# Depthwise convolution of a decoder trunk: full 128x128 matrices or four 64x64 tiles

### What does this kernel compute?

```
h = rms_norm(x, mix_norm_g[l])
a, gl, u_pool, g_conv, g_pool = split(h @ w_in[l])
yc = a * sigmoid(gl)                                   # (B,S,512)
yc = causal_dwconv(yc, conv_dw_w[l]) + conv_dw_b[l]    # 31 taps, each channel for itself
yc = silu(layer_norm(yc, conv_ln_g[l], conv_ln_b[l])) @ w_conv_out[l]
zp = multiscale_pool(u_pool)                           # trailing means over 2, 4, 8, 16
yp = einsum("bsgc,gcd->bsgd", zp, w_pool_grp[l]) * pool_scale[l]
x = x + (sigmoid(g_conv) * yc + sigmoid(g_pool) * yp) @ w_out[l]
x = x + cross_attention(rms_norm(x), mem)              # 4 heads, 256 memory tokens
up = causal_dwconv(rms_norm(x) @ w_up[l], ffn_dw_w[l]) # 3 taps
x = x + (gelu(gate) * val) @ w_down[l]
```

### What was edited?

Sixteen groups of 32 channels become eight pairs. A CV tile now holds 16 channels by four phases on partitions 0 to 63 and 16 others on 64 to 127, and each step of a pair is four matmuls of 64x64: half i of the partitions of tile j goes to half j of the partitions of PSUM bank i. The bank then holds the same 32 channels as before, so that evictions, statistics and LayerNorm stay. VectorE builds the weights of a pair in one operation as large as one group's before. A GLU chunk is copied in eight transfers of 16 channels instead of four of 32. The scheduler learns "joint" writers, so that the transfers into the halves of a tile don't wait for each other.

```diff
 def prep_taps(inp):
-    out = np.zeros((2, NG, 32, 4, NTAP, 4), np.float32)
+    out = np.zeros((2, NPAIR, 2, 2, 16, 4, NTAP, 4), np.float32)
...
-    out[:, 0:128] = (p[:, None] // 4) == (p[None, :] // 4)
+    out[:, 0:64] = ((p[:, None] % 64) // 4) == (np.arange(64)[None, :] // 4)
...
-    def add(self, eng, fn, reads=(), writes=(), dma_sem=None):
+    def add(self, eng, fn, reads=(), writes=(), dma_sem=None, joint=None):
...
             def to_phases(c):
-                for r in range(4):
-                    g = 4 * c + r
-                    src = GLU[c].ap[32 * r:32 * r + 32, :]
-                    dst = CV[g].ap[:, 8:264]
+                for r in range(8):
+                    a, i, j = 2 * c + r // 4, r // 2 % 2, r % 2
+                    src = GLU[c].ap[16 * r:16 * r + 16, :]
+                    slot = CV[2 * a + j]
+                    dst = slot.ap[64 * i:64 * i + 64, 8:264]
...
             def do_taps(g):
                 tw = TW0[g] if g < 3 else TWR.next()
-                o_ap = tw.ap.rearrange("p (m i j) -> p m i j", m=NTAP, j=4)
+                o_ap = tw.ap.rearrange("p (m i j) -> p m i j", m=2 * NTAP, j=4)
...
-            def conv_group(g):
-                tw = tws.pop(g)
-                ps = P.next()
+            def conv_pair(a):
+                tw = tws.pop(a)
+                pss = [P.next(), P.next()]
                 for m in range(NTAP):
-                    MM(ps.v(0, 256), tw.v(m * 128, (m + 1) * 128), CV[g].v(8 - m, 264 - m), m == 0, m == NTAP - 1)
...
+                    for i in range(2):
+                        for j in range(2):
+                            w = tw.v((j * NTAP + m) * 64, (j * NTAP + m + 1) * 64)
+                            x_ = CV[2 * a + j].v(8 - m, 264 - m)
+                            o_ap = pss[i].ap[64 * j:64 * j + 64, 0:256]
+                            w_ap = w.ap[64 * i:64 * i + 64, :]
+                            x_ap = x_.ap[64 * i:64 * i + 64, :]
+                            S.add("pe", lambda h, o=o_ap, w_=w_ap, x=x_ap, m=m: h.matmul(o, lhsT=w_, rhs=x, start=m == 0, stop=m == NTAP - 1),
+                                  reads=w.keys + x_.keys, writes=pss[i].v().keys)
...
             for u in range(4):
                 do_up(u)
-                for g in ((0,), (1, 2), (3, 4), (5,))[u]:
-                    conv_group(g)
+                if u < 3:
+                    conv_pair(u)
             for q in range(5):
-                for g in (6 + 2 * q, 7 + 2 * q):
-                    conv_group(g)
+                conv_pair(3 + q)
                 done.add(q)
                 gate_half(q)
```

More of the change, by code:

```diff
@@ L26 @@
 TWG = NTAP * 4
+NPAIR = 8
+TWP = 2 * TWG
 def block_table():
@@ L123, in prep_taps @@
 def prep_taps(inp):
-    out = np.zeros((2, NG, 32, 4, NTAP, 4), np.float32)
+    out = np.zeros((2, NPAIR, 2, 2, 16, 4, NTAP, 4), np.float32)
     for l in range(2):
-        w = inp["conv_dw_w"][l].reshape(31, NG, 32)
+        w = inp["conv_dw_w"][l].reshape(31, NPAIR, 2, 2, 16).transpose(0, 1, 3, 2, 4)
         for j in range(4):
@@ L131, in prep_taps @@
                     if 0 <= lag <= 30:
-                        out[l, :, :, j, m, jo] = w[30 - lag]
-    return np.ascontiguousarray(out.transpose(2, 3, 0, 1, 4, 5).reshape(128, 2 * NG * TWG))
+                        out[l, :, :, :, :, j, m, jo] = w[30 - lag]
+    return np.ascontiguousarray(out.transpose(3, 4, 5, 0, 1, 2, 6, 7).reshape(128, 2 * NPAIR * TWP))
 def prep_masks():
     p = np.arange(128)
-    out = np.empty((128, 256), np.float32)
-    out[:, 0:128] = (p[:, None] // 4) == (p[None, :] // 4)
-    out[:, 128:256] = ((p[:, None] % 4) == (p[None, :] % 4)) / 512.0
+    out = np.empty((128, 192), np.float32)
+    out[:, 0:64] = ((p[:, None] % 64) // 4) == (np.arange(64)[None, :] // 4)
+    out[:, 64:192] = ((p[:, None] % 4) == (p[None, :] % 4)) / 512.0
     return out
@@ L148, in __init__ @@
         self.dma_sems = {}
-    def add(self, eng, fn, reads=(), writes=(), dma_sem=None):
+    def add(self, eng, fn, reads=(), writes=(), dma_sem=None, joint=None):
         deps = set()
+        first = {}
         for k in reads:
@@ L154, in add @@
             if t is not None:
-                deps.add(t)
+                deps.update(t[1])
         for k in writes:
             t = self.last_w.get(k)
+            rs = self.readers.get(k)
+            before = set(rs.values()) if rs else set()
             if t is not None:
[L159 to L162, removed]
+                if joint is not None and t[0] == joint:
+                    before |= t[2]
+                else:
+                    before.update(t[1])
+            first[k] = before
+            deps |= before
         idx = len(self.ops[eng])
@@ L174, in add @@
         for k in writes:
-            self.last_w[k] = tok
+            t = self.last_w.get(k)
+            if joint is not None and t is not None and t[0] == joint:
+                self.last_w[k] = (joint, t[1] + [tok], t[2] | first[k])
+            else:
+                self.last_w[k] = (joint, [tok], first[k])
             self.readers[k] = {}
@@ L290, in build_nc @@
     vecs = nc.dram_tensor("vecs", [128, NV], F32, kind="ExternalInput").ap()
-    taps = nc.dram_tensor("taps", [128, 2 * NG * TWG], F32, kind="ExternalInput").ap()
-    masks = nc.dram_tensor("masks", [128, 256], F32, kind="ExternalInput").ap()
+    taps = nc.dram_tensor("taps", [128, 2 * NPAIR * TWP], F32, kind="ExternalInput").ap()
+    masks = nc.dram_tensor("masks", [128, 192], F32, kind="ExternalInput").ap()
     yT = nc.dram_tensor("yT", [nseq, D, TT_], F32, kind="ExternalOutput").ap()
@@ L309, in build_nc @@
         ONES1t = sb("ONES1", 128, BF16)
-        TAPt = sb("TAP", 2 * NG * TWG, BF16)
-        MASKt = sb("MASK", 256, BF16)
+        TAPt = sb("TAP", 2 * NPAIR * TWP, BF16)
+        MASKt = sb("MASK", 192, BF16)
         INVCt = sb("INVC", 16, F32)
@@ L337, in build_nc @@
         TAP = whole(TAPt, "TAP", 2)
-        MASK = Buf(MASKt[:, 0:128], "MASK", 2)
-        ONESP = Buf(MASKt[:, 128:256], "MASK", 2, 256)
+        MASK = Buf(MASKt[:, 0:64], "MASK", 2)
+        ONESP = Buf(MASKt[:, 64:192], "MASK", 2, 128)
         INVC = whole(INVCt, "INVC", 4)
@@ L746, in mixer @@
             tws = {}
+            phase_tag = ("cv", now["b"], hf, l)
             def ev_a(c):
@@ L753, in to_phases @@
             def to_phases(c):
-                for r in range(4):
-                    g = 4 * c + r
-                    src = GLU[c].ap[32 * r:32 * r + 32, :]
-                    dst = CV[g].ap[:, 8:264]
+                for r in range(8):
[3 more added lines that the diff above has]
+                    dst = slot.ap[64 * i:64 * i + 64, 8:264]
                     S.add("sp", lambda h, src=src, dst=dst: h.dma_start(out=dst, in_=src),
-                          reads=GLU[c].v().keys, writes=CV[g].v(8, 264).keys, dma_sem="cv%d" % g)
+                          reads=GLU[c].v().keys, writes=slot.v(8, 264).keys, dma_sem="cv%d_%d" % (i, 2 * a + j), joint=phase_tag)
             def ev_gl(c):
@@ L780, in do_taps @@
                 tw = TW0[g] if g < 3 else TWR.next()
-                o_ap = tw.ap.rearrange("p (m i j) -> p m i j", m=NTAP, j=4)
-                m_ap = MASK.ap.rearrange("p (i j) -> p i j", j=4).unsqueeze(1).to_broadcast([128, NTAP, 32, 4])
-                tv = TAP.v((l * NG + g) * TWG, (l * NG + g + 1) * TWG)
-                w_ap = tv.ap.rearrange("p (m j) -> p m j", j=4).unsqueeze(2).to_broadcast([128, NTAP, 32, 4])
+                o_ap = tw.ap.rearrange("p (m i j) -> p m i j", m=2 * NTAP, j=4)
+                m_ap = MASK.ap.rearrange("p (i j) -> p i j", j=4).unsqueeze(1).to_broadcast([128, 2 * NTAP, 16, 4])
+                tv = TAP.v((l * NPAIR + g) * TWP, (l * NPAIR + g + 1) * TWP)
+                w_ap = tv.ap.rearrange("p (m j) -> p m j", j=4).unsqueeze(2).to_broadcast([128, 2 * NTAP, 16, 4])
                 S.add("dve", lambda h: h.tensor_tensor(out=o_ap, in0=m_ap, in1=w_ap, op=ALU.mult),
@@ L839, in mixer @@
             stats = []
-            def conv_group(g):
-                tw = tws.pop(g)
-                ps = P.next()
+            def conv_pair(a):
+                tw = tws.pop(a)
+                pss = [P.next(), P.next()]
                 for m in range(NTAP):
-                    MM(ps.v(0, 256), tw.v(m * 128, (m + 1) * 128), CV[g].v(8 - m, 264 - m), m == 0, m == NTAP - 1)
[L846 to L857, removed]
+                    for i in range(2):
[7 more added lines that the diff above has]
+                                  reads=w.keys + x_.keys, writes=pss[i].v().keys)
+                if 3 <= a < NPAIR - 3:
+                    do_taps(a + 3)
+                for i in range(2):
+                    if a >= 2 and pool_ops:
+                        pool_ops.pop(0)()
+                    g, ps = 2 * a + i, pss[i]
+                    ys = SQR.next()
+                    bias = vcol(LB + 8 + g)
+                    ACT(ys.v(0, 256), ps.v(0, 256), AF.Identity, bias=bias)
```

(5 more changed lines are left out.)

### What did one profiled run look like?

The page is one execution under the profiler, slowest core; times in us unless marked ns, Lnnn a source line. Parts: engine busy times, 40 slices in busy tenths (PEclk is TensorE's granted clock), DMA queues, the critical chain, the costliest instruction groups (busy, mean ns, idle before and its releaser), DMA issues.

```text
span 3960.0 us, 56824 instructions; the slowest of 8 cores (3921.7 to 3960.0 us)
## 1 busy us (share of the span) xinstructions
PE 3809.3 (96%) x18176; PEld 1776.8 (45%) x18176; DVE 2580.8 (65%) x3384; ACT 1955.8 (49%) x3811; POOL 206.6 (5%) x379
## 2 busy tenths in 40 slices
PE   6999999999899999999989999999999999999998
PEld 2444454444444445444444444544444444454443
DVE  3648765487555876559666487564966559655677
ACT  3546444464444644456444564444644456453544
POOL 1000010000000000000010000100000000000000
PEclk9999999999999999999999999999999999999999
DMA  6543363535852346324574534534346424352342
GB/s 138 126 86 70 67 108 63 95 60 90 167 108 54 60 74 120 60 55 71 108 141 107 93 58 78 100 71 86 70 110 141 108 50 80 62 114 54 59 78 72
DMA packets 108816, 348.20 MB, mean 88 GB/s; under 512 B 11888, under 2 KB 46960, under 8 KB 83952
## 3 DMA queue, kind: packets, MB, share of 16 engines
q0 software_dynamic: 41760, 275.11, 39.3%
q1 hardware_dynamic: 66768, 69.46, 6.2%
HBM read 586.05 MB, written 16.78 MB: 152 GB/s over the span
## 4 chain that ended last, share of the span: by engine, by line
PE 89%; DVE 4%; DMA 3%; issue 2%; ACT 2%; SPq 1%; DVEq 0%; ACTq 0%; POOLq 0%; POOL 0%
PE ps L424 89%; DMA AR<-AR 2%; DVE X L401 1%; DVE F L411 1%; DVE F L976 1%; DVE SQ L401 1%; ACT AR L397 1%; DVE H L411 0%; DMA AR<-xT 0%; ACT F L397 0%; SPq L674 0%; DVE X L411 0%; DMA RING<-wst 0%; ACT SQ L397 0%; SPq L889 0%
## 5 line engine op out<-in xcount | busy, mean ns | idle before, releaser
L424 PE MATMUL ps<-H,RING 128*128 128x512 bf16 x10240 | 2254.4, 380 | 33.7 <-ACT F L397 13.8
L424 PEld LDWEIGHTS ps<-H,RING 128*128 128x128 bf16 x10240 | 1001.2, 98 | 1246.1 <-issue 62.7
L424 PE MATMUL ps<-AR,RING 128*128 128x512 bf16 x4864 | 1074.7, 381 | 22.5 <-DVE F L976 20.2
L397 ACT ACTIVATE AR<-ps 128x512 bf16<-128x512 f32 (+1 forms) x1040 | 607.6, 600 | 633.2 <-PE ps L424 606.1
L411 DVE SCALAR_TENSOR_TENSOR F<-AR,VEC,F 128x1024 f32<-128x1024 bf16 (+1 forms) x576 | 687.9, 1194 | 113.7 <-ACT F L397 69.7
L424 PEld LDWEIGHTS ps<-AR,RING 128*128 128x128 bf16 x4864 | 476.3, 98 | 607.2 <-issue 43.0
L397 ACT ACTIVATE SQ<-X 128x512 bf16<-128x512 f32 x384 | 240.7, 629 | 557.3 <-DVE X L401 554.3
L401 DVE TENSOR_TENSOR X<-ps,X 128x512 f32<-128x512 f32 x512 | 341.6, 685 | 263.0 <-PE ps L424 262.4
L397 ACT ACTIVATE GB<-F 128x1024 bf16<-128x1024 f32 (+1 forms) x224 | 206.9, 938 | 288.9 <-DVE F L411 288.1
L515 POOL DMA_DIRECT2D RING<-wst x280 | 148.0, 529 | 3464.4 <-PE ps L424 3449.8
L397 ACT ACTIVATE GB<-ps 128x512 bf16<-128x512 f32 x240 | 139.1, 599 | 337.0 <-PE ps L424 335.5
(11 more groups left out here) (79 smaller groups left out, 1913.8 us busy)
## 6 DMA issues: line engine op xcount, KB each, us to landing
RING<-wst POOLq DMA_DIRECT2D x184, 1024.0 KB, 9.7
RING<-wst POOLq DMA_DIRECT2D x64, 704.0 KB, 7.8
RING<-wst POOLq DMA_DIRECT2D x32, 768.0 KB, 6.5
AR<-AR SPq DMA_DIRECT2D x256, 64.0 KB, 4.7
X<-xT SPq DMA_DIRECT2D x64, 256.0 KB, 10.5
yT<-X SPq DMA_DIRECT2D x64, 256.0 KB, 19.4
AR<-xT SPq DMA_DIRECT2D x40, 256.0 KB, 7.1
WX<-wst POOLq DMA_DIRECT2D x8, 1280.0 KB, 16.4
```

What stands on the lines that cost most here:

```text
L397: S.add("act", lambda h: h.activation(out=out.ap, in_=in_.ap, func=func, scale=s, **kw), reads=rd, writes=out.keys)
L424: S.add("pe", lambda h: h.matmul(out.ap, lhsT=lhsT.ap, rhs=rhs.ap, start=start, stop=stop), reads=lhsT.keys + rhs.keys, writes=out.keys)
```

### How long did it take before?

| What | Value |
|---|---|
| Median of three runs | 3966.23 us (3957.39 to 3968.29) |
| Profiled execution, span of its slowest core | 3960.0 us (cores: 3921.7 to 3960.0) |
| TensorE matmul, busy | 3809.3 us (96%), 18176 matmuls |
| TensorE weight load, busy | 1776.8 us (45%), overlaps the matmuls |
| VectorE / ScalarE, busy | 2580.8 us (65%) / 1955.8 us (49%) |
| Chain that ended last | PE 89%, DVE 4%, DMA 3%, issue 2%, ACT 2% |
| Mean granted TensorE clock, slowest core | 0.993 |

### Faster or slower?

The edit saved 1.2% of the run time.

The changed kernel takes 3,916.68 us (median of four runs, 3,914.66 to 3,923.1), before 3,967.26 us in the same comparison; the ratio is 0.9884 (95% interval 0.9855 to 0.9913), 1.2% faster. 3,922 us had been predicted, in a range from 3,890 to 3,985 us.

What follows compares the result with a forecast made beforehand. The prediction took TensorE to bound the convolution: 126 us of matmuls, at best 63 us less, with partly overlapping weight loads 81 us, so 45 us saved. It forecast 3,922 us, range 3,890 to 3,985 us.

Steps and rivals of the forecast that it cites:

- TensorE bounds the loop: Second half of the convolution: TensorE's matmuls follow each other without a gap and set the pace, the loop returning every 4.13 us.
- 63 us in all, if four tiles run in the time of one: Convolution matmuls, 126 us on the path: each pair would fall from 2.0 to 1.0 us, saving 63 us in all.
- The weight loads: Half-width loads in each four-matmul step: 0.196 us a step one after another, expected mostly overlapped at 0.14 us, 81 us total.
- The changes of tile size: TensorE going between small and full tiles around the convolution's pairs: should cost a few us.
- the sum of 45 us: Expected saving in the convolution's matmuls: 126 us falling to 81 us with steps of some 0.14 us.
- ScalarE near its limit, but not over it: Evictions and gate in the convolution loop: 3.0 us on ScalarE against TensorE's new 3.1 to 3.5 us, so no stop.
- VectorE's halved builds give nothing: Weight builds on VectorE: losing half of 128 builds of 0.75 us was to bring no gain.
- the transfers may cost a few us: Phase copies double to 32 a stage; waits of 30.5 us at the first group could grow by a few us.
- Tiles that run one after the other, 3.9 us a pair and 4,090 us: Strongest way to slower: array quarters not together, 3.9 us a pair instead of 2.0, about 4,090 us; slower overall had 0.15.

### Why was the prediction right?

**The main cause.** Four 64x64 tiles of the array work at the same time: four matmuls start within some 10 ns, and the next four 0.110 us after the first of them, the interval (0.109 to 0.110 us) at which full 128x128 matmuls of 256 columns started before. So 72 steps a stage do the work of 144, and the convolution's loop, which TensorE bounds before and after, returns every 3.37 us instead of 4.13 us. 64 pairs x 0.76 us = 48.6 us; the medians differ by 50.6 us (ratio 0.9884, 0.9855 to 0.9913). With the same 36 matmuls of a pair merely ordered tile by tile, the program took 4,026.95 us, 110 us more than the changed kernel and more than the kernel before; with two tiles at a time it kept a third of the gain (ratio to before 0.9959). With everything of the change but its matmuls (half the weight builds, twice the transfers, joint writers) it took 3,972 us, and 3,952 to 3,966 us in three more runs by the cores of one die, against 3,951 to 3,970 us of the kernel before beside it.

**TensorE bounds the loop: held.** The prediction read that from matmuls without a gap between them. The faster rate came out as time: 48.6 us in the loop, 50.6 us between the medians.

**63 us in all, if four tiles run in the time of one: held.** The prediction put the convolution's matmuls at 126 us and half of that as the most to be saved. 18 starts of 0.109 us a pair became nine steps of 0.110 us. The Trainium skill's page "TensorE: Matmul & The Clock Gate", part 3, states about 4 ns of issue for each further tile; the trace agrees, with 3 to 4 ns.

**The weight loads: mis-sized.** The prediction reckoned with 0.049 us for a 64-column load (half of the 0.098 us of a full one) and expected the four loads of a step to overlap mostly, at 0.14 us a step. One load lasts 0.107 us, more than a full one; but loads into different tiles overlap as the matmuls do (936 loads in 23.7 busy us), so a step inside a pair stays at 0.109 to 0.110 us. That term, 64 x 9 x 0.031 = 18 us, was too much.

**The changes of tile size: mis-sized the other way.** "A few us" was expected, and the sum of 45 us holds nothing for them. Before a pair, the first tile matmul starts 0.309 us after the last full one, where 0.216 us is the interval of full ones of 512 columns; behind it the next full matmul starts 0.202 us after the last tile matmul, where the next step would have come after 0.100 us (both are medians of the 64 pairs). These 0.093 and 0.102 us, a first step that is 0.02 us longer and a first full matmul that is 0.01 us longer make 0.23 us a pair: 64 x 0.23 = 15 us, and 63 - 15 = 48 us. With full matmuls put between the nine steps of a pair, 320 more round trips, each cost 0.23 us, and the kernel ended 64 to 73 us later. The Trainium skill's page "TensorEngine Tiling (Array Packing)", key properties, says that a change of tiling mode drains the engine. The trace agrees in that each change costs some 0.1 us. That the engine drains in it is not shown by itself. One rival is the weight load: the first one behind a change starts only 2 to 4 ns before its matmul, where inside a pair a load starts 0.1 us ahead. But with the pair's matmuls ordered tile by tile, the first load of a further tile starts just as late (some 2 ns ahead) without a change of size, and there the tile's next start merely comes 0.02 us later. By that the late load accounts for the 0.02 us of the first step, and not for the 0.1 us in front of it.

So the mechanism was right, and the closeness of the number is partly luck: the sum of 45 us came out near 48.6 us because two wrong terms, 18 us too much for the loads and 15 us left out for the changes, nearly cancelled.

**ScalarE near its limit, but not over it: held.** The prediction set 3.0 us of evictions against 3.1 to 3.5 us of TensorE a pair. The loop of a pair took 3.37 us, and on the slowest core TensorE waited for ScalarE's statistics inputs once, 0.2 us.

**VectorE's halved builds give nothing, the transfers may cost a few us: the first held, the second didn't happen.** The builds fell from 128 to 64 of 0.75 us. TensorE's wait for phase copies in front of the first group was 25.9 us after and 30.5 us before, on the slowest core of each; of four cores compared each with itself, all waits for such copies came to between 4.5 us less and 1.9 us more than before.

**Tiles that run one after the other, 3.9 us a pair and 4,090 us: did not happen**, and where the order lists one tile's matmuls after the other's, a pair took 2.84 us and not 3.9 us.

### What carries over to other kernels?

Block-diagonal weights that fill a full 128x128 matrix waste its off-diagonal blocks. Four 64x64 tiles halve the number of steps, and where TensorE bounds the stage that is time: here a pair fell from 1.96 to 1.20 us, the changes of tile size included. The program has to list the tiles in turn, step by step, and not one tile's steps after the other's. Count the changes between tiled and full matmuls: here one round trip costs 0.23 us, as much as two steps of 256 columns, so tile work should come in runs that are long against that (nine steps here, 0.98 us). A weight load that looks too long for its step is no argument by itself: see first whether loads into different tiles overlap. Here a load of 0.107 us just fits a step of 0.110 us; what it does to matmuls of fewer columns, no run shows.

### What did the runs show of the hardware?

A 64x64 weight load lasts longer (107 ns) than one of 128x128 (98 ns), but four go at once. Going from full matmuls to tiles and back costs 0.23 us, found in the pairs and again in 320 additional round trips. With nine matmuls to one tile and then nine to the next, the two tiles, by the spacing of the starts, still overlap for about four matmuls at each change of tile: 36 matmuls took 2.84 us, where 36 x 0.110 us in a line would be 3.96 us. Matmuls of one tile alone come 0.110 us apart, as full ones do. So the rate of a badly ordered list isn't simply that of one tile, and two tiles in turn kept a third of the gain, but tile by tile it was all lost.
